# Hybrid encoder layer: latent projection in high and low parts, gates ahead of the last modulation sums, tile 0's norm folded into its turn

### What is the reference?

```python
mod = (silu(c) @ w_ada + b_ada)                       # 1024 x 6144
sh1, sc1, gt1, sh2, sc2, gt2 = split(mod, 6)
h = rmsnorm(x, g_pre_mix) * (1 + sc1) + sh1
proj = h @ w_in                                       # q latent 384, kv latent 256, rope key, qg, kg, vg, gate ranks, r
q, k, v = up-projections of rmsnorm(latents), rope    # 4 heads, softmax attention over 512 keys
la = log_sigmoid(gl @ w_gate + b_gate) / 16           # both directions; chunks of 64, running sums
o_gla = rmsnorm(gla(qg, kg, vg, la)) * silu(r)
x = x + gt1 * rmsnorm(concat([o_mla, o_gla]) @ w_out, g_post_mix)
h = rmsnorm(x, g_pre_ffn) * (1 + sc2) + sh2
# peer: scores of h @ w_peer_q against two sets of 128 sub-keys, top 16 of each and of their sums,
# then for each of 8 heads x 16: y += softmax(score) * gelu(expert_u[e] . h) * expert_v[e]
x = x + gt2 * rmsnorm(peer(h), g_post_ffn)
```

### What does the change do?

Three things are changed together. The four latent tiles are projected in high and low parts too: ScalarE makes the high parts of the weights and rows as they arrive, GpSimd the low parts of the four weight chunks and of six rows, VectorE of the last two; the modulation weights 4 to 7 are loaded by the SP queue instead of GpSimd's. VectorE adds the gate bias, and forms all four running sums, before the last modulation sums (the add before 16 to 23, the running sums before 22 and 23), and the first two decays of ScalarE and their products on GpSimd stand ahead of the copies of vg and of the zeroing. For tile 0 the second norm's token factor is put into a scaled identity, by which a matmul turns the residual rows; scale and shift are applied per feature as the result is read, by ScalarE for four feature blocks and by VectorE for the other four. Some buffers change places for this (not shown).

```diff
             load_x(3)
             load_win(0)
-            for n in range(1, 8):
+            for n in range(4, 8):
+                sp.wait_ge(ada_used, 2 * (n - 3))
+                if n % 2 == 0:
+                    load_win(n // 2 - 1)
+                sp.dma_start(ada[:, n % 4], ada_d[:, n, :, :]).then_inc(ada_late[n % 4], 16)
+            for n in range(3, 8):
                 sp.wait_ge(ada_used, min(4 * n - 2, 16))
                 load_win(n)
...
             pool.wait_ge(c_in, 16)
-            for n in range(8):
+            for n in range(4):
                 if n == 1:
                     pool.wait_ge(x_in[1], 16)
-                if n >= 4:
-                    pool.wait_ge(ada_used, 2 * (n - 3))
                 g.dma_start(ada[:, n % 4], ada_d[:, n, :, :]).then_inc(ada_in[n % 4], 16)
 
+            def low_weights(n):
+                pool.wait_ge(w_hi, n + 1)
+                link(g.tensor_tensor(wlo[n % 8], wring[:, n % 8], whi[n % 4].bitcast(f32), ALU.subtract), w_lo)
+
+            def low_rows(k):
+                pool.wait_ge(h1_hi, k + 1)
+                link(g.tensor_tensor(h1lo[k], h1T[:, k], h1hi[k].bitcast(f32), ALU.subtract), h1_lo)
+
+            low_weights(0)
+            low_rows(0)
+            low_weights(1)
+            low_rows(1)
+            low_rows(2)
+            low_weights(2)
+            low_rows(3)
+            low_rows(4)
+            low_weights(3)
+            low_rows(5)
             for n in range(4, IN_CHUNKS):
-                pool.wait_ge(w_hi, n - 3)
-                link(g.tensor_tensor(wlo[n % 8], wring[:, n % 8], whi[n % 4].bitcast(f32), ALU.subtract), w_lo)
-
+                low_weights(n)
+
+            def decayed_keys(i):
+                pool.wait_ge(decay_ready, 2 * i + 1)
+                link(g.tensor_tensor(kinv[:, i], kgT[:, i % 2], gtmp[i % 2][:, 1], ALU.mult), kdec_ready)
+                pool.wait_ge(decay_ready, 2 * i + 2)
+                link(g.tensor_tensor(kdecT[:, i], kgT[:, i % 2], gtmp[i % 2][:, 2], ALU.mult), kdec_ready)
+
+            decayed_keys(0)
+            decayed_keys(1)
             pool.wait_ge(vg_done, NT)
             for d in range(2):
                 for h in range(GLA_H):
                     r0 = 64 * (1 - h % 2)
                     link(g.memset(qdec[r0:r0 + 64, d, h], 0.0), zeros_ready)
-
-            for i in range(4):
-                pool.wait_ge(decay_ready, 2 * i + 1)
-                link(g.tensor_tensor(kinv[:, i], kgT[:, i % 2], gtmp[i % 2][:, 1], ALU.mult), kdec_ready)
-                pool.wait_ge(decay_ready, 2 * i + 2)
-                link(g.tensor_tensor(kdecT[:, i], kgT[:, i % 2], gtmp[i % 2][:, 2], ALU.mult), kdec_ready)
+            decayed_keys(2)
+            decayed_keys(3)
...
-            for d in range(KD):
-                act.wait_ge(xT_done, d + 1)
-                act.wait_ge(mod1_ready, d + 1)
-                tell(a.activation(h1T[:, d], ps[:, 4 + d % 4], ACT.Identity, scale=mod[:, 2 * d:2 * d + 1],
-                                  bias=mod[:, 2 * d + 1:2 * d + 2]), h1_ready)
-                if d >= 4:
-                    if d == 4:
-                        act.wait_ge(xT_done, KD)
-                    for k in (2 * d - 8, 2 * d - 7):
-                        act.wait_ge(h1_ready, k + 1)
-                        tell(a.activation(h1hi[k], h1T[:, k], ACT.Copy), h1_hi)
-
-
-            def proj_copy(i, out, **kw):
-                act.wait_ge(lat_done, i + 1)
-                tell(a.activation(out, ps[:, i % 4], kw.pop("func", ACT.Copy), **kw), proj_act)
-
             def split_weights(n):
 
                 act.wait_ge(win_in[n % 8], 16 * (n // 8 + 1))
-                if 8 <= n < 14:
+                if 4 <= n < 7:
+                    act.wait_ge(rows_used, 2 * (n - 3))
+                elif n == 7:
+                    act.wait_ge(lat_done, 4)
+                elif 8 <= n < 14:
                     act.wait_ge(lat_done, n - 3)
                 elif 14 <= n < 17:
                     act.wait_ge(gate_chunk, n - 13)
                 elif n == 17:
                     act.wait_ge(rg_done, NT)
                 tell(a.activation(whi[n % 4], wring[:, n % 8], ACT.Copy), w_hi)
+
+            for d in range(KD):
+                if d % 2 == 0:
+                    split_weights(d // 2)
+                act.wait_ge(xT_done, d + 1)
+                act.wait_ge(mod1_ready, d + 1)
+                tell(a.activation(h1T[:, d], ps[:, 4 + d % 4], ACT.Identity, scale=mod[:, 2 * d:2 * d + 1],
+                                  bias=mod[:, 2 * d + 1:2 * d + 2]), h1_ready)
+                act.wait_ge(h1_ready, d + 1)
+                tell(a.activation(h1hi[d], h1T[:, d], ACT.Copy), h1_hi)
+
+
+            def proj_copy(i, out, **kw):
+                act.wait_ge(lat_done, i + 1)
...
-            for t in range(NT):
-                act.wait_ge(vg_done, t + 1)
-                tell(a.activation(vg[:, t], ps[:, 4 + t], ACT.Copy), vg_evac)
-
...
+            decays(0)
+            decays(1)
+            for t in range(NT):
+                act.wait_ge(vg_done, t + 1)
+                tell(a.activation(vg[:, t], ps[:, 4 + t], ACT.Copy), vg_evac)
...
-                if u in (1, 3, 5, 8):
-                    decays((1, 3, 5, 8).index(u))
+                if u in (1, 3):
+                    decays(2 + u // 2)
...
-                act.wait_ge(x1_ready, 2 * t + 2)
+                act.wait_ge(x1_ready, 2 * t + (3 if t else 2))
...
             def copy_h2T(t):
                 act.wait_ge(h2T_done, t + 1)
-                for j in range(2 if t else 1):
+                if t == 0:
+                    for d in range(4):
+                        ins = a.activation(h2T[:, d, 0:P], ps[:, out_banks(0), d * P:(d + 1) * P], ACT.Identity,
+                                           scale=mod[:, SC2 + d:SC2 + d + 1], bias=mod[:, SH2 + d:SH2 + d + 1])
+                    tell(ins, h2T_evac)
+                    return
+                for j in range(2):
                     tell(a.activation(h2T[:, 4 * j:4 * j + 4, t * P:(t + 1) * P],
                                       ps[:, out_banks(t) + j].rearrange("p (d q) -> p d q", d=4), ACT.Copy), h2T_evac)
...
             for k in range(KD):
                 pe.wait_ge(h1_ready, k + 1)
                 if k < 4:
                     for t in range(NT):
                         last = nc.tensor.transpose(ps[:, 4 + k, t * P:(t + 1) * P],
-                                                   xn[:, t, (k + 4) * P:(k + 5) * P], ident)
+                                                   xn[t][:, (k + 4) * P:(k + 5) * P], ident)
                     last.then_inc(xT_done, 1)
-                pe.wait_ge(win_in[k // 2], 16)
-                w = wring[:, k // 2].rearrange("p (k m) -> p k m", k=2)
+                pe.wait_ge(w_hi, k // 2 + 1)
+                pe.wait_ge(h1_hi, k + 1)
+                hi, lo = parts(k // 2, 2)
                 for i in range(4):
-                    last = mm(ps[:, i], w[:, k % 2, i * P:(i + 1) * P], h1T[:, k], start=(k == 0),
-                              stop=(k == KD - 1), skip_group_check=True)
+                    mm(ps[:, i], hi[:, k % 2, i * P:(i + 1) * P], h1hi[k], start=(k == 0), stop=False,
+                       skip_group_check=True)
+                pe.wait_ge(w_lo, k // 2 + 1)
+                for i in range(4):
+                    mm(ps[:, i], lo[:, k % 2, i * P:(i + 1) * P], h1hi[k], start=False, stop=False,
+                       skip_group_check=True)
+                pe.wait_ge(h1_lo, k + 1)
+                for i in range(4):
+                    last = mm(ps[:, i], hi[:, k % 2, i * P:(i + 1) * P], h1lo[k], start=False, stop=(k == KD - 1),
+                              skip_group_check=True)
                     if k == KD - 1:
                         last.then_inc(lat_done, 1)
                 if k < KD - 1:
                     last.then_inc(rows_used, 1)
 
 
-            def parts(n, kt):
-                return [w.rearrange("p (k m) -> p k m", k=kt) for w in (whi[n % 4], wlo[n % 8])]
-
             def proj_tile(i):
-                pe.wait_ge(w_hi, i - 3)
+                pe.wait_ge(w_hi, i + 1)
                 pe.wait_ge(proj_act, i - 3)
                 hi, lo = parts(i, KD)
                 for k in range(KD):
-                    if i == 4:
-                        pe.wait_ge(h1_hi, k + 1)
                     mm(ps[:, i % 4], hi[:, k], h1hi[k], start=(k == 0), stop=False)
                 for k in range(KD):
-                    if i == 4:
-                        pe.wait_ge(h1_lo, k + 1)
                     mm(ps[:, i % 4], hi[:, k], h1lo[k], start=False, stop=False)
-                pe.wait_ge(w_lo, i - 3)
+                pe.wait_ge(w_lo, i + 1)
                 for k in range(KD):
...
             def transpose_h2(t):
-                pe.wait_ge(h2_ready, t + 1)
+                if t:
+                    pe.wait_ge(h2_ready, t + 1)
+                else:
+                    pe.wait_ge(x1_ready, 3)
```

(100 more changed lines are left out.)

### Where does the old version spend its time?

The page is one execution under the profiler, slowest core; times in us unless marked ns, Lnnn a source line. Parts: engine busy times, 40 slices in busy tenths (PEclk is TensorE's granted clock), DMA queues, the critical chain, the costliest instruction groups (busy, mean ns, idle before and its releaser), DMA issues.

```text
span 1575.1 us, 15752 instructions
## 1 busy us (share of the span) xinstructions
PE 1204.5 (76%) x4649; PEld 430.2 (27%) x4649; DVE 1139.9 (72%) x2629; ACT 713.5 (45%) x1983; POOL 629.7 (40%) x570
## 2 busy tenths in 40 slices
PE   5999898898997998887776666666666666666665
PEld 3666465443332322222221111111111111111110
DVE  6898647878778576766677777777777777777754
ACT  4435423657566454444344444444444444443333
POOL 1542303334445445444444444444434444444440
PEclk9999999998999999999997667766767766676776
DMA  9952417999999999999999999999999999999994
GB/s 359 353 219 102 181 34 288 424 412 420 426 426 397 426 426 427 426 426 426 425 428 426 427 427 425 428 426 426 426 428 427 427 426 426 427 427 426 427 427 199
DMA packets 88551, 603.72 MB, mean 383 GB/s; under 512 B 10129, under 2 KB 10417, under 8 KB 19345
## 3 DMA queue, kind: packets, MB, share of 16 engines
q0 software_dynamic: 74880, 545.29, 82.3%
q1 hardware_dynamic: 13424, 57.16, 9.7%
q10 hardware_dynamic: 160, 0.26, 0.0%
HBM read 599.78 MB, written 2.11 MB: 382 GB/s over the span
## 4 chain that ended last, share of the span: by engine, by line
DMA 48%; PE 23%; DVE 20%; ACT 6%; issue 2%; POOL 1%; DVEq 0%; ACTq 0%; SPq 0%; POOLq 0%
DMA arena<-in_uv,arena 47%; PE ps L1272 9%; DVE arena L1733 7%; DVE arena L1402 3%; PE ps L1174 3%; PE ps L1213 2%; PE ps L928 2%; PE ps L1199 1%; ACT arena L807 1%; ACT arena L800 1%; PE ps L1063 1%; ACT L796 1%; ACT L789 1%; ACT arena L796 1%; DMA arena<-in_ada 1%
## 5 line engine op out<-in xcount | busy, mean ns | idle before, releaser
L1272 PE MATMUL ps<-arena 128*64 128x512 f32 x2048 | 712.5, 793 | 332.9 <-ACT arena L807 331.6
L575 POOL DMA_INDIRECT arena<-in_uv,arena x512 | 564.7, 1103 | 792.8 <-PE ps L1272 695.1
L1733 DVE CUSTOM_DVE_ANT_0 arena<-arena 128x1024 f32<-128x1024 f32 x512 | 624.1, 1225 | 319.4 <-DMA arena<-in_uv,arena 315.2
L796 ACT ACTIVATE arena<-arena 128x1 f32<-128x1 f32 x512 | 103.3, 202 | 620.0 <-DVE arena L1733 616.7
L1272 PEld LDWEIGHTS ps<-arena 128*64 128x64 f32 x2048 | 125.2, 162 | 781.5 <-ACT arena L807 712.5
L807 ACT ACTIVATE arena<-arena 128x64 f32<-128x64 f32 x512 | 178.0, 348 | 48.3 <-ACT arena L800 1.1
L800 ACT ACTIVATE arena<-arena 128x1 f32<-128x1 f32 x512 | 150.8, 294 | 18.5
L1213 PE MATMUL ps<-arena 128*128 128x384 f32 x256 | 113.8, 536 | 0.0
L1402 DVE CUSTOM_DVE_ANT_0 arena<-arena 128x1024 f32<-128x1024 f32 x48 | 64.6, 1400 | 2.2 <-DMA arena<-in_ada 1.9
L1174 PE MATMUL ps<-arena 128*128 128x512 f32 x128 | 64.1, 607 | 0.0
L1213 PEld LDWEIGHTS ps<-arena 128*128 128x128 f32 x256 | 39.7, 190 | 87.5 <-issue 83.7
(11 more groups left out here) (247 smaller groups left out, 1182.8 us busy)
## 6 DMA issues: line engine op xcount, KB each, us to landing
arena<-in_ada SPq DMA_DIRECT2D x16, 1024.0 KB, 5.9
arena<-in_wpq SPq DMA_DIRECT2D x28, 512.0 KB, 7.7
arena<-in_win SPq DMA_DIRECT2D x18, 512.0 KB, 7.3
arena<-in_ada POOLq DMA_DIRECT2D x8, 1024.0 KB, 9.2
arena<-in_uv,arena POOLq DMA_INDIRECT x512, 22.0
arena<-in_wout SPq DMA_DIRECT2D x2, 2048.0 KB, 9.4
arena<-in_x SPq DMA_DIRECT2D x7, 512.0 KB, 7.6
out_y<-arena SPq DMA_DIRECT2D x14, 128.0 KB, 8.6
```

Of the source, the lines that this page charges most:

```text
L575: g.indirect_dma_start(ring[slot], None, uv_d, bass.IndirectOffsetOnAxis(ap=eidx[:, n % 4, c, j:j + 1], axis=0),).then_inc(rows_in[slot], 16)
L796: tell(a.activation(agelu[:, n % 4, j, c:c + 1], adot[:, n % 4, j, c:c + 1], ACT.Gelu), gelu_done)
L1272: last = mm(ps[half * HALF:(half + 1) * HALF, 2 * (t % 2) + c], dg[:, m % 4], rows[:, D + half * 512:D + (half + 1) * 512], start=(n % PH ...
L1733: v.tensor_tensor_reduce(out=rows, in0=rows, in1=twice[t][:, c], scale=1.0, scalar=0.0, op0=ALU.mult, op1=ALU.add, accum_out=adot[:, n % 4 ...
```

### How long did it take before?

| what | value |
|---|---|
| median of three runs | 1577.29 us (1575.3 to 1580.12) |
| profiled execution, its own time | 1576.94 us |
| its span | 1575.1 us |
| busy: TensorE, VectorE, ScalarE, GpSimd | 1204.5, 1139.9, 713.5, 629.7 us |
| start of the first expert gather | 250.18 us |
| DMA rate and busy share, 800 to 1500 us | 427 GB/s, 1.01 |
| DMA rate and busy share, 200 to 240 us | 53 GB/s, 0.20 |
| TensorE busy, 40 to 60, 60 to 80, 80 to 100, 100 to 120, 120 to 140 us | 20.0, 20.0, 17.3, 20.0, 20.0 us |
| TensorE's wait for L1623 ahead of tile 0's transposes | 1.84 us |
| GpSimd, one weight difference (L531, 128x1024) | 2.747 us |

### What was expected?

The prediction took the expert gathers, with DMA always busy from 260 us, to bound the kernel, so an earlier first gather shortens it. Its terms summed to 16 us, less 2 for new waits: 1563 us, range 1556 to 1573.

### What happened to the run time?

New time over old: 1.0055, so slower.

The changed kernel took 1586.88 us (median of four runs, 1584.74 to 1590.28) against 1577.24 us before: ratio 1.0055, 95% interval 1.0036 to 1.0074. It is slower by some 9 us. The profiled execution took 1584.74 us, its span is 1582.9 us.

The account below looks back on a forecast made before the run.

Parts of the forecast that it names:

- The end follows the first gather: Expert gathers set the last 1,325 us; moving the first gather (250.2 us) forward moves the end by about as much.
- The latent projection, 4.5 us gained: Latent stage: matmuls in parts free 5.9 us of TensorE over eight row tiles; with GpSimd's 19 us of differences, 4.5 counted.
- VectorE 8 us earlier at the rope tables, 2 us gained: Rope tables: VectorE, without six row differences, arrives about 8 us earlier; 2 of TensorE's 2.7 us wait saved.
- The gates, 7 us: Gates: TensorE's 4.4 us stall at the late decays and the eight slow matmuls after it go, 7 us saved.
- Tile 0, 2.5 us: Tile 0: less of TensorE's 1.8 us norm wait and slow query matmuls; scaled-identity turning starts earlier in two passes, 2.5 us.
- The way to the other side: Latent stage: GpSimd's differences starve TensorE, clock halves, 15 us more; late modulation rows cancel gains: 1592 us; slower 0.04.

### Why was the prediction wrong?

The main cause first. The change gives GpSimd ten subtractions that read SBUF (four of 128x1024, six of 128x512) while VectorE forms the modulation sums on which each row of the latent projection waits, and the two engines then take turns. VectorE's first eight sums were done at 52.6 us instead of 39.9. The change without these ten subtractions had them at 38.6 us and took 1568.4 us. Ten such subtractions with no reader, added to the kernel before, gave the same 52.6 us and 1586.3 us, against 1586.9 us of the whole change and 1577.2 us of before; fourteen zeroings there, 14 us of work that only writes SBUF, left the sums at 39.9 us and the kernel at 1575.4 us. The Trainium skill, SBUF — State Buffer, section "Who interferes with whom", says that a VectorE instruction with two SBUF inputs contends with a GpSimd instruction that reads SBUF and not with one that only writes it. It calls this an exclusive lock, in which the order of issue decides who is blocked. The traces agree: products of 1.2 us were stretched to 3.3 us beside the added subtractions and stayed at 1.22 us beside the zeroing.

**The end follows the first gather.** The prediction took the shift of the first gather for the shift of the end. That held within some 4 us: from first to last issue the gathers took 1291.0 us before and 1292.3 us after, and 1291 to 1296 us in the runs of this study. After the change the first gather came 5.6 us later, the profiled execution took 7.8 us more and the median 9.6 us more. For small gains it was too generous: with the gates and norm alone, 3.8 us at the first gather became 1.7 us of the median, which the interval doesn't part from zero.

**The latent projection, 4.5 us gained: the step that failed.** The prediction counted GpSimd's 19 us of differences and compared them with TensorE's pace. It put at nothing what they do to VectorE, which sets the pace of the rows; that was 12.7 us at the first eight sums. With the latent part alone the kernel took 1585.8 us, 8.4 us more than before. The gain on TensorE itself is real: with the same matmuls and no subtractions the latents were done at 47.8 us, against 51.6 before. That is 3.8 us, near the 4.5 counted, if the low parts cost nothing. How much of the loss is VectorE's delay and how much TensorE's own waits for differences, 5.8 us, was not parted; the added subtractions, whose results nobody reads, show that the delay alone can make a loss of this size. The sign was readable beforehand: in the kernel before, the products of 1.2 us take 3.4 us from 71 to 81 us, exactly while GpSimd makes weight differences (three in 9.6 us from 70.3 us):

```profile
70.34 9.62 POOL L531 TENSOR_TENSOR wlo<-arena,whi 128x1024 fp32r<-128x1024 f32 x3 [5.78 <-ACT whi L623]
...
70.97 3.42 DVE L1402 CUSTOM_DVE_ANT_0 arena<-arena 128x1024 f32<-128x1024 f32 x1
...
74.32 3.38 DVE L1402 CUSTOM_DVE_ANT_0 arena<-arena 128x1024 f32<-128x1024 f32 x1
```

**VectorE 8 us earlier at the rope tables, 2 us gained: failed for the same reason**, and for a second one. It came 8.1 us later, and of this 5.6 us was a wait for the positions, a load queued behind the eighth weight chunk, which itself waits for VectorE's sums. Before the change VectorE was still at its row differences when they landed. With the positions loaded early the change took 1580.9 us. TensorE's wait for the rotated key, of which the prediction hoped to save 2 us, grew from 2.7 to 3.9 us.

**The gates, 7 us: the right mechanism, mis-sized.** The 4.4 us stall went, and the eight slow matmuls behind it. But the moved modulation sums made the modulation rows late: with gates and norm alone TensorE waited 2.2 us for them, and the twelve matmuls behind that wait took 7.1 instead of 5.3 us. Net 2.4 us in that trace. The prediction had named this delay only as part of the unlikely bad case.

**Tile 0, 2.5 us: mis-sized.** The prediction hoped to save a wait for the norm and slow query matmuls. The turn needed no wait and the query matmuls ran at 0.12 us each instead of 0.21, but the turn's four small scaled reads by ScalarE held the first query matmul for 1.6 us, and another wait of 1.4 us for ScalarE came behind it. With gates and norm alone the query began 3.6 us earlier, of which the gates had brought 2.4, so about 1.3 us stay for the norm. Both sizes are uncertain: in the kernel with zeroings, whose gates and norm are unchanged, the last 16 up-projections came 1.4 us and the first gather 2.5 us earlier than before.

**The way to the other side** that the prediction named was GpSimd's differences too, but through TensorE: starved by them, with its clock at half. TensorE did wait 5.8 us for differences, and its granted clock was 0.83 of 2.4 GHz from 40 to 60 us, so part of that stretch ran at 1.2 GHz. In the kernel with added subtractions it was 1.00 there and the sums ended at the same 52.6 us: the low clock isn't needed for the loss.

The parts add up. By the ratios to before, the latent part alone (1.0063) and the other two alone (0.9993) make 1.0056 together, and the whole change measured 1.0055. At the first gather of the single traces they don't: 7.3 us later and 3.8 us earlier make 3.5, against 5.6. In the profiled execution of the change the matmuls behind the gates ran at 0.43 us for a while, which cost 2.7 us (the granted clock was 0.83 from 120 to 140 us):

```profile
127.51 0.63 PE L1023 MATMUL ps<-wlo,h1hi 128*128 128x512 f32 x1
127.93 0.63 PE L1023 MATMUL ps<-whi,h1lo 128*128 128x512 f32 x1
```

With the positions loaded early, and the gates in the same order, these matmuls ran at 0.23 us, as they did with the latent part alone. So the slow stretch need not come with the new order of the gates; why this execution has it stays open.

### What carries over to other kernels?

Before work is given to GpSimd, look at what VectorE does meanwhile: if GpSimd reads SBUF and VectorE has two SBUF inputs, both on a critical path, their times add, however idle GpSimd looks. The trace shows it as VectorE instructions that last longer, not as waits, so compare the duration of the same instruction beside and apart from GpSimd's, that of the smallest ones too: here adds of two elements made up most of the delay. And when one order removes a wait, look up who consumed what was moved back, and price the wait that begins there.

### What did the runs show of the hardware?

VectorE and GpSimd take turns by whole instructions. With ten subtractions added to the kernel before and both engines always ready, every product of VectorE that met one lasted its own 1.2 us and a whole subtraction's remainder (3.3 us or 2.3 us), and GpSimd's ten subtractions took 23.5 us. Even an add of two elements a partition took 2.2 us when it began inside a subtraction. A one-input instruction is held too: a `TENSOR_SCALAR` of 128x512 of the rope tables, SBUF to SBUF, takes 0.43 us alone and 2.5 us when it begins inside a weight difference, in the kernels before and after alike. In the timeline of the kernel before, beside GpSimd's subtraction and, in another line of the same form, apart from it:

```profile
55.48 2.53 POOL L531 TENSOR_TENSOR wlo<-arena,whi 128x1024 fp32r<-128x1024 f32 x1 [0.47 <-ACT whi L623]
55.79 2.50 DVE L1444 TENSOR_SCALAR arena<-arena 128x512 f32<-128x512 f32 x1
...
60.97 0.43 DVE L1450 TENSOR_SCALAR arena<-arena 128x512 f32<-128x512 f32 x1
```

With gates and norm alone, twelve matmuls of 128x512 took 7.1 us after a wait of 2.2 us, against 5.3 us without it, so that the wait cost 4.0 us, nearly twice its length. This doesn't follow every such wait: after 2.3 us with the latent part alone, 2.4 us with the positions early and 3.2 us with the added subtractions, the gates' matmuls ran at 0.23 us each from the start. What decides it wasn't tried.
